# Windowed attention: values held in the array, probabilities streamed through it, and scores issued one head earlier

## The chip, the core and the metric

The kernel runs on one core of a Trainium2 chip. The metric is the device time of one execution in microseconds. The kernel before took 1198.11 us, the median of three runs (1193.68 to 1208.54). One more execution was recorded by the hardware profiler; every row below is from it.

The engines have short names: PE is TensorE (its weight loads are listed apart as PEld), DVE is VectorE, ACT is ScalarE, POOL is GpSimd, SP is the engine that issues most of the loads. Each takes its instructions strictly in the order of its own queue, and a wait on a semaphore holds everything behind it in that queue.

## The reference

One layer over 1024 latent tokens and 256 context tokens, of width 1024, in float32. A first projection gives queries (8 heads of 64), keys and values (2 groups, each shared by 4 query heads) and the input of a convolution branch. The attention works on blocks of 128 queries; each query reads, in one softmax, a learned sink, all 256 context keys, and the latent keys within 128 positions:

```
s_ctx = einsum("bqhgd,bkhd->bhgqk", qb, k_ctx) * scale
s_loc = where(valid, einsum("bqhgd,bkhd->bhgqk", qb, kb) * scale, -1e30)
p = softmax(concatenate([sink_col, s_ctx, s_loc], axis=-1))
o = einsum("bhgqk,bkhd->bqhgd", p[..., 1:1+n_ctx], v_ctx) + einsum("bhgqk,bkhd->bqhgd", p[..., 1+n_ctx:], vb)
```

Attention output and the convolution branch (31 taps, layer norm, SiLU) go through one output projection; then comes a gated MLP of hidden width 2816 with a width-3 convolution.

## The kernel before

The program runs in stages: modulation and input projections, then the attention (about 240 to 433 us of the span), then output projection and MLP. The change is within the attention.

**Groups, items, heads.** The attention runs over 16 groups (`NGRP`). Group n is query block i = n // 2 with key group g = n % 2, and holds 4 heads (`GQ`). Its keys are 2 context tiles and 3 latent tiles of 128; the first and last query block have 2 latent tiles. So a group has 5 items (key tiles), and groups 0, 1, 14 and 15 have 4: 76 items in all.

**What PE does, in its order** (the loop over `n` and `j` in the tensor block). At step (n, j) PE issues:
- `scores(n + 1, j)`, for j < 4: the scores of one head of the *next* group, 9 matmuls (6 for heads of the first and last query block), into one of two pairs of PSUM banks. `score_bank` alternates between the pairs, so the scores of head hh (counted over all groups) wait until the exponentials of head hh - 2 are done: `pe.wait_ge(exp_done, hh - 1)`.
- `turn(n, j)`: four transposes that turn item j's probabilities, one per head, into PSUM bank 4 or 5. At j = 0 it waits for all four exponentials of its own group.
- at j = 3 (`OUT_AT`), `turn_outputs(n - 1)`: two transposes of the finished outputs of the group before.
- `values(n, j - 1)`, behind the transposes: four float32 matmuls, one per head, with the turned probabilities (128x128) as weights and the values (128x64) moving, accumulated over the items in bank 6.

After the last step comes `values(n, m - 1)`. In groups 0 and 1 six late transposes of queries and keys (`turn_qk`) are put in; in groups 10 to 15 `beside` puts in small matmuls of the layer norm and the modulation.

**What ACT does.** At the start of group n it takes the exponential of the four sinks (which waits for DVE, L983). Then for each item j: copy the turned probabilities out of PSUM (`pt`, L989; three buffers, so it waits for `values` of three items back), and then `exps(n + 1, j)` (L920): the exponentials of the next group's head j, which read its scores and DVE's maximum and write the probabilities. Later come `output_high`, squares for the layer norm, and the placing of late queries and keys.

**What DVE does.** For each item j: `maxima(n + 1, j)` (L1182, L1185), and behind it a share of other work: in groups 1 to 9 the convolution's taps (L249 and others, 4 or 5 in a group), in groups 10 to 15 the layer norm. At j = 3 `output_low`. At the group's end it adds and inverts the four denominators (L1315, L1317), waits for the last `values`, and scales the outputs (L1322, `on`). Then it starts the next group with the sinks' arguments (L1267).

**POOL and SP** sum the second modulation's weights beside all this by DMA.

Of the kernel before, what the change touches and what calls it, by code (L numbers as in the profile page):

```python
# [18 lines left out]
ALU = mybir.AluOpType  # L19
# [3 lines left out]
P = 128  # L23
# [45 lines left out]
def build(nc, x, c, ctx, c_ctx, w_mod, b_mod, norm_mix_w, w_in, q_norm_w, k_norm_w, sink_logit,  # L69
# [3 lines left out]
    with es:  # L73
# [11 lines left out]
        oT, o_hi, o_lo, silu5 = sem("oT"), sem("o_hi"), sem("o_lo"), sem("silu5")  # L85
# [201 lines left out]
        on = at(15, "on", [P, GQ * HD])  # L287
        sqc = [at(kib, f"sqc{ct}", [P, T]) for ct, kib in enumerate((99, 103, 139, 77))]
# [46 lines left out]
        OUT_AT = lambda n: 4 if n == LN + 1 else 3  # L335
# [12 lines left out]
        with ExitStack() as s1:  # L348
# [8 lines left out]
            mod_mm, natw_done, ab_done = (sem1(n) for n in ("mod_mm", "natw_done", "ab_done"))  # L357
# [18 lines left out]
            pt_T, pt_out, pv_mm, on_done = (sem1(n) for n in ("pt_T", "pt_out", "pv_mm", "on_done"))  # L376
# [150 lines left out]
            def _(pe):  # L527
# [36 lines left out]
                def mod_item(k):  # L564
                    pe.wait_ge(wm_in[WM_SEM[k][0]], 16 * WM_SEM[k][1])
                    if k == 0:
                        pe.wait_ge(natw_done, 1)
# [40 lines left out]
                def turn_qk(it):  # L608
                    m, kind = items[it]
                    if it == 0:  # L610
                        pe.wait_ge(u_done, CTL)
                    if it >= IN_GROUPS:
                        pe.wait_ge(qkT_out, it)
                    elif it >= 2:
# [74 lines left out]

                def turn_outputs(n):  # L690
                    pe.wait_ge(on_done, n + 1)
                    if n == 0:
                        pe.wait_ge(qkT_out, len(items))
                    bank_read(n + 1)
                    for r in range(2):
                        last = pe.transpose(ps[:, 7, r * P:(r + 1) * P], on[:, r * P:(r + 1) * P], ident[:])
                    last.then_inc(oT, 1)

                def mean(n, hh):
                    pe.wait_ge(o_lo, n - 1)  # L700
                    pe.wait_ge(ln_sum, 3)
                    pe.wait_ge(ln_dve, CTL * hh) if hh else None
                    pe.matmul(ps[:, 7, :], meanw[:], sqc[0][:, half(hh)], start=True, stop=True).then_inc(ln_mm, 1)

                def variance(n, hh):
                    pe.wait_ge(ln_dve, 2 * CTL + hh)
                    pe.wait_ge(o_lo, n - 1)
# [37 lines left out]
                def bank_read(n):  # L745
                    if LN + 1 <= n <= LN + 3:
                        pe.wait_ge(ln_dve, 2 * CTL + n - LN - 1)
                    if n >= 2:
                        pe.wait_ge(o_lo, n - 1)
# [27 lines left out]
                for n in range(NGRP):  # L777
                    m = len(key_tiles(n // NG))
                    for j in range(m):
                        if (n, j) == (0, 0):  # L780
                            scores(1, 0)
                            scores(1, 1)
                        elif (n, j) != (0, 1) and n + 1 < NGRP and j < GQ:
                            scores(n + 1, j)
                        turn(n, j)
                        if n < 2 and j < 3:
# [3 lines left out]
                        if n and j == OUT_AT(n):  # L790
                            turn_outputs(n - 1)
# [4 lines left out]
                turn_outputs(NGRP - 1)  # L796
# [3 lines left out]
            def _(act):  # L800
# [122 lines left out]
                def output_high(n):  # L923
                    i, g = divmod(n, NG)
                    act.wait_ge(oT, n + 1)
                    act.activation(hx[:, 2 * g:2 * g + 2, 0, i * P:(i + 1) * P],
                                   ps[:, 7, 0:2 * P].rearrange("p (r q) -> p r q", r=2), ACT.Copy).then_inc(o_hi, 1)
# [52 lines left out]
                for n in range(NGRP):  # L980
# [3 lines left out]
                    for j in range(len(kts)):  # L984
# [7 lines left out]
                        if n and j == OUT_AT(n):  # L992
# [6 lines left out]
                        if n < 2 and j < 3:  # L999
# [8 lines left out]
            def _(dve):  # L1008
# [15 lines left out]
                def split_qkv(k):  # L1024
# [5 lines left out]
                                nat.unsqueeze(2).to_broadcast([P, KT, HD // 2, 2])).then_inc(natw_done, 1)  # L1030
# [157 lines left out]
                def output_low(n):  # L1188
# [3 lines left out]
                                      in0=ps[:, 7, 0:2 * P].rearrange("p (r q) -> p r q", r=2),  # L1192
# [70 lines left out]
                for n in range(NGRP):  # L1263
# [4 lines left out]
                    for j in range(len(kts)):  # L1268
# [42 lines left out]
                        if n and j == OUT_AT(n):  # L1311
                            output_low(n - 1)
                    dve.wait_ge(sexp_done, n + 1)
                    dve.wait_ge(exp_done, GQ * (n + 1))
                    dve.tensor_tensor(out=s[:, 2, :], in0=s[:, 2, :], in1=s[:, 3, :], op=ALU.add).then_inc(den_done, 1)  # L1315
                    dve.wait_ge(den_done, 2 * n + 1)
                    dve.reciprocal(s[:, 2, :], s[:, 2, :]).then_inc(den_done, 1)  # L1317
                    dve.wait_ge(den_done, 2 * n + 2)
# [3 lines left out]
                    dve.tensor_tensor(out=on[:].rearrange("p (h d) -> p h d", h=GQ),  # L1322
                                      in0=ps[:, 6, 0:GQ * HD].rearrange("p (h d) -> p h d", h=GQ),
                                      in1=s[:, 2, :].unsqueeze(2).to_broadcast([P, GQ, HD]), op=ALU.mult).then_inc(on_done, 1)
# [83 lines left out]
        with ExitStack() as s4:  # L1408
# [274 lines left out]
            def _(act):  # L1683
                def output_high(n):
                    i, g = divmod(n, NG)
                    act.wait_ge(oT, n + 1)
                    act.activation(hx[:, 2 * g:2 * g + 2, 0, i * P:(i + 1) * P],
                                   ps[:, 7, 0:2 * P].rearrange("p (r q) -> p r q", r=2), ACT.Copy).then_inc(o_hi, 1)
# [158 lines left out]
            def _(dve):  # L1847
                both = lambda b: ps[:, b:b + 2, :].rearrange("p b n -> p (b n)")
                def output_low(n):
# [3 lines left out]
                                      in0=ps[:, 7, 0:2 * P].rearrange("p (r q) -> p r q", r=2),  # L1853
# [389 lines left out]
```

## Time and profile before

| | us |
|---|---|
| median of 3 runs | 1198.11 |
| profiled execution | 1199.23 |
| its span, first to last instruction | 1197.4 |
| attention, groups 1 to 9 (256.2 to 363.7 of the span) | 107.5 |
| attention, groups 10 to 15 (363.7 to 432.7 of the span) | 69.0 |

The profiled execution is 1.8 us longer than its span and 1.1 us above the median. A row of the timeline tells the start, the length, the engine, the line, what is written and read, how many instructions are merged, and in brackets the idle time of the engine just before and what released it. Matmuls overlap in the array: a row's length runs from its first start to its last end, so the cost of a piece of PE work is read from start to start.

### The profile page before, as it was taken

The page shows a single profiled execution, that of the slowest core. Times are in us where ns is not written, and L with a number is a line of the kernel's source. Part 1 is how long each engine was busy: PE and PEld are TensorE (multiplying, and loading weights), DVE is VectorE, ACT ScalarE, POOL GpSimd, SP SyncE. Part 2 cuts the span into 40 slices and gives each one's busy share as a digit, 9 for nine tenths or more (in the row PEclk, how much of TensorE's full clock was granted, in tenths as well). Part 3 has the DMA queues.
Part 4 walks back from the last instruction along what each step waited for, and adds up shares of the span by engine and source line. Part 5 has one row for each costly group of instructions (what it writes and reads, how often), then busy time and mean ns, then how long its engine had stood idle before and what let it go on. Part 6 is the DMA issues. An engine that isn't in the chain of part 4 may idle for free.

```text
span 1197.4 us, 17074 instructions
## 1 busy us (share of the span) xinstructions
PE 1138.2 (95%) x5953; PEld 969.7 (81%) x5953; DVE 936.9 (78%) x1428; ACT 573.9 (48%) x981; POOL 290.2 (24%) x331
## 2 busy tenths in 40 slices
PE   7899999989898999998799999999999999999996
PEld 7778888889898887776688787878888878888885
DVE  1479988769897664469999999999999875867763
ACT  4362346756565765545444434344434444444441
POOL 2100011115455000002544545463600030000111
PEclk9999999979999999999899999999999999999998
DMA  9321555519999514212444453535333284443474
GB/s 368 132 76 62 128 102 110 114 64 223 251 264 256 151 53 158 106 69 89 155 162 152 146 175 123 175 123 175 123 122 105 88 298 159 115 115 96 119 165 69
DMA packets 103090, 171.77 MB, mean 143 GB/s; under 512 B 9322, under 2 KB 62690, under 8 KB 102004
## 3 DMA queue, kind: packets, MB, share of 16 engines
q1 hardware_dynamic: 82388, 104.70, 26.4%
q0 software_dynamic: 20640, 66.27, 23.5%
q8 instruction: 37, 0.61, 0.2%
q14 instruction: 25, 0.20, 0.1%
HBM read 112.21 MB, written 31.46 MB: 120 GB/s over the span
## 4 chain that ended last, share of the span: by engine, by line
PE 33%; DVE 16%; issue 8%; ACT 5%; DVEq 1%; ACTq 0%; POOL 0%
PE ps L1603 11%; PE ps L1653 6%; PE ps L1654 6%; PE ps L1655 6%; PE ps L1568 5%; DVE y L2016 4%; DVE w_op L1915 3%; DVE w_raw L1933 2%; DVE y L2012 2%; ACT w_op L1724 2%; ACT y L1804 2%; DVE u L2005 1%; DVE s_sum L1933 1%; ACT h_first L1717 0%; DVE scal L2047 0%
## 5 line engine op out<-in xcount | busy, mean ns | idle before, releaser
L1603 PE MATMUL ps<-t_op,w_op 128*128 128x512 f32 x1056 | 247.6, 390 | 3.2 <-DVE cv L2005 1.8
L1603 PEld LDWEIGHTS ps<-t_op,w_op 128*128 128x128 f32 x1056 | 197.6, 188 | 47.4 <-issue 4.3
L1603 PE MATMUL ps<-hx,w_op 128*128 128x512 f32 x792 | 192.4, 396 | 10.7 <-DVE u L2005 7.5
L1603 PEld LDWEIGHTS ps<-hx,w_op 128*128 128x128 f32 x792 | 150.8, 191 | 45.0 <-DVE u L2005 6.5
L1724 ACT ACTIVATE w_op<-w_raw 128x512 fp32r<-128x512 f32 x132 | 80.0, 623 | 199.5 <-DVE w_raw L1933 190.8
L1653 PE MATMUL ps<-dnh,ah 128*128 128x512 f32 x308 | 120.0, 390 | 1.6 <-DVE dnl L2023 1.6
L1655 PE MATMUL ps<-dnh,al 128*128 128x512 f32 x308 | 119.8, 389 | 0.0
L1654 PE MATMUL ps<-dnl,ah 128*128 128x512 f32 x308 | 119.8, 389 | 0.0
L1915 DVE TENSOR_TENSOR w_op<-w_raw,w_op 128x512 fp32r<-128x512 f32 x132 | 101.4, 782 | 10.0 <-ACT w_op L1724 8.2
L1824 ACT ACTIVATE ah<-hid 128x512 fp32r<-128x512 f32 x77 | 48.6, 632 | 116.7 <-PE ps L1655 112.7
L2023 DVE TENSOR_TENSOR al<-hid,ah 128x512 fp32r<-128x512 f32 x77 | 53.3, 692 | 48.8 <-ACT ah L1824 48.0
L686 PE MATMUL ps<-vraw,pt 128*128 128x64 f32 x608 | 80.4, 278 | 8.6 <-ACT pt L989 8.6
L2161 POOL DMA_DIRECT2D wd<-in_w_down x44 | 32.1, 730 | 228.3 <-DVE h_first L1904 158.1
L686 PEld LDWEIGHTS ps<-vraw,pt 128*128 128x128 f32 x608 | 76.2, 197 | 12.2 <-ACT pt L989 9.3
L1568 PE MATMUL ps<-wo_op,hx 128*128 128x512 f32 x336 | 79.4, 392 | 0.3 <-PEq L348 0.3
L1568 PEld LDWEIGHTS ps<-wo_op,hx 128*128 128x128 f32 x336 | 62.4, 188 | 14.1 <-issue 1.1
L1653 PEld LDWEIGHTS ps<-dnh,ah 128*128 128x128 f32 x308 | 57.8, 188 | 14.5 <-DVE dnl L2023 2.4
L1655 PEld LDWEIGHTS ps<-dnh,al 128*128 128x128 f32 x308 | 57.8, 188 | 12.0
L1654 PEld LDWEIGHTS ps<-dnl,ah 128*128 128x128 f32 x308 | 57.8, 188 | 11.9
L1182 DVE TENSOR_REDUCE scal<-ps 128x1 f32<-128x640 f32 (+1 forms) x64 | 50.3, 785 | 19.8 <-PE ps L659 10.4
L2167 POOL TENSOR_TENSOR wd<-wd 128x256 f32<-128x256 f32 x44 | 45.3, 1029 | 71.4 <-DMA wd<-in_w_down 69.7
L920 ACT ACTIVATE p<-ps,scal,msq 128x640 f32<-128x640 f32 (+1 forms) x60 | 51.8, 864 | 18.4 <-DVE scal L1185 16.1
(287 smaller groups left out, 2393.3 us busy)
## 6 DMA issues: line engine op xcount, KB each, us to landing
w_raw<-in_w_up SPq DMA_DIRECT2D x44, 512.0 KB, 5.0
wm<-in_w_mod SPq DMA_DIRECT2D x32, 512.0 KB, 6.1
sums<-wm POOLq DMA_DIRECT2D x32, 512.0 KB, 8.4
wd<-in_w_down POOLq DMA_DIRECT2D x44, 256.0 KB, 3.3
w_down_sums<-wd POOLq DMA_DIRECT2D x44, 256.0 KB, 2.8
dn_raw<-w_down_sums SPq DMA_DIRECT2D x44, 256.0 KB, 2.6
hid_scratch<-hid SPq DMA_DIRECT2D x20, 512.0 KB, 4.2
hid<-hid_scratch POOLq DMA_DIRECT2D x20, 512.0 KB, 5.4
```

What stands on the lines that cost most here:

```text
L686: last = pe.matmul(ps[:, 6, hl * HD:(hl + 1) * HD], pt[:, it % NPT, hl * P:(hl + 1) * P], vraw[:, kts[j], g, :], start=(j == 0 and hl == 0 ...
L920: act.activation(probs(n)[:, hl, 0:w], score_ap(hh, w), ACT.Exp, scale=msq[:, CT + n // NG, GQ * (n % NG) + hl:GQ * (n % NG) + hl + 1], bi ...
L1182: dve.reduce_max(s[:, 0, hl:hl + 1], score_ap(hh, w), axis=AX.X, negate=True).then_inc(max_done, 1)
L1568: last = pe.matmul(ps[:, b + hh, :], a, wo_half(k, lo, hh), start=(k == 0 and v == 0 and lo == 0), stop=(k == KT - 1 and v == 1))
L1603: last = pe.matmul(bank_of(p, s), w_op[p][w][:, k, :], rows_of(p, k, v), start=(start and k == 0 and w == 0 and v == 0), stop=(k == KH - 1 ...
L1653: pe.matmul(o, ah[b][:, c_], dnh[b][:], start=start, stop=False, skip_group_check=True)
L1654: pe.matmul(o, ah[b][:, c_], dnl[b][:], start=False, stop=False, skip_group_check=True)
L1655: return pe.matmul(o, al[b][:, c_], dnh[b][:], start=False, stop=(i == NK2 - 1), skip_group_check=True)
L1724: act.activation(w_op[p][0][:], w_part(s, p), ACT.Copy).then_inc(up_hi, 1)
L1824: act.activation(ah[n % 3][:], down_rows(p, i), ACT.Copy).then_inc(dn_hi, 1)
L1915: dve.tensor_tensor(out=w_op[p][1][:], in0=w_part(s, p), in1=f(w_op[p][0][:]), op=ALU.subtract).then_inc(up_lo, 1)
L2023: dve.tensor_tensor(out=lo[n % 3][:], in0=src, in1=f(hi[n % 3][:]), op=ALU.subtract).then_inc(dn_split, 1)
```

## The change

- **Values.** `values` holds the values (128x64) as weights and lets the probabilities move: two matmuls for each item instead of four, each with the probabilities of two heads (256 columns), the one into partitions 0 to 63 and the other into 64 to 127 of bank 6. The outputs so come out turned, and `turn_outputs` goes.
- **Denominators.** As the outputs now have the queries along the free axis, the inverted denominators must be turned too: `denominators(n)`, at j = 3 (4 in group 11) ahead of `turn(n, j)`, multiplies each head's inverted denominators, repeated to 64 columns of weights, with the identity (128 columns moving), four float32 matmuls into bank 7. ACT copies them to `r_den` behind the exponentials of that step. DVE adds and inverts the denominators at j = 1 instead of at the group's end, and scales the outputs with `r_den`, still at the end of the group.
- **Outputs.** `output_high` (now j = 1) and `output_low` (now j = 2) read `on` from SBUF.
- **Scores.** At step (n, j) PE issues the scores of head 4(n + 1) + j + 1 instead of 4(n + 1) + j: those of head j + 1 of the next group, and at j = 3 those of head 0 of the group after next. The order on ACT and DVE, the two pairs of banks and the wait in `scores` stay.
- The last three late transposes of queries and keys move to (1, 1), (1, 2) and (2, 1).

```diff
@@ values, denominators (tensor)
                     pe.wait_ge(pt_out, it + 1)
+                    heads = pt[:, it % NPT, :].rearrange("p (r two q) -> p r two q", r=2, two=2)
+                    for v in range(2):
+                        last = pe.matmul(ps[v * HD:(v + 1) * HD, 6, 0:2 * P], vraw[:, kts[j], g, :], heads[:, :, v, :],
+                                         start=(j == 0), stop=(j == len(kts) - 1))
+                    last.then_inc(pv_mm, 1)
+
+                def denominators(n):
+                    pe.wait_ge(den_done, 2 * n + 2)
+                    pe.wait_ge(qkT_out, IN_GROUPS + sum(1 for g_, _ in ITEMS_AT if g_ <= n))
+                    if n:
+                        pe.wait_ge(den_out, n)
+                    bank_read(n)
                     for hl in range(GQ):
-                        last = pe.matmul(ps[:, 6, hl * HD:(hl + 1) * HD], pt[:, it % NPT, hl * P:(hl + 1) * P], vraw[:, kts[j], g, :],
-                                         start=(j == 0 and hl == 0), stop=(j == len(kts) - 1), skip_group_check=True)
-                    last.then_inc(pv_mm, 1)
-
-                def turn_outputs(n):
...
-                    for r in range(2):
-                        last = pe.transpose(ps[:, 7, r * P:(r + 1) * P], on[:, r * P:(r + 1) * P], ident[:])
-                    last.then_inc(oT, 1)
+                        r, v = divmod(hl, 2)
+                        last = pe.matmul(ps[v * HD:(v + 1) * HD, 7, r * P:(r + 1) * P], st[n % 2][:, 2, hl:hl + 1].to_broadcast([P, HD]), ident[:],
+                                         start=True, stop=True)
+                    last.then_inc(den_T, 1)
@@ the loop (tensor)
                         if (n, j) == (0, 0):
                             scores(1, 0)
-                            scores(1, 1)
-                        elif (n, j) != (0, 1) and n + 1 < NGRP and j < GQ:
-                            scores(n + 1, j)
+                        hh = GQ * (n + 1) + j + 1
+                        if j < GQ and hh < GQ * NGRP:
+                            scores(*divmod(hh, GQ))
+                        if j == DEN_AT(n):
+                            denominators(n)
                         turn(n, j)
-                        if n < 2 and j < 3:
+                        if (n, j) in ITEMS_AT:
                             turn_qk(turned)
                             turned += 1
                         beside(n, j)
-                        if n and j == OUT_AT(n):
-                            turn_outputs(n - 1)
                         if j:
                             values(n, j - 1)
                     values(n, m - 1)
                 row_sums(0)
-                turn_outputs(NGRP - 1)
                 row_sums(1)
@@ the loop (scalar)
                         if n + 1 < NGRP and j < GQ:
                             exps(n + 1, j)
-                        if n and j == OUT_AT(n):
+                        if j == DEN_AT(n):
+                            act.wait_ge(den_T, n + 1)
+                            if n:
+                                act.wait_ge(on_done, n)
+                            act.activation(r_den[:], ps[:, 7, 0:2 * P], ACT.Copy).then_inc(den_out, 1)
+                        if n and j == 1:
                             output_high(n - 1)
@@ the group's end (vector)
-                        if n and j == OUT_AT(n):
+                        if n and j == 2:
                             output_low(n - 1)
...
                     dve.wait_ge(pv_mm, first_item[n + 1])
+                    dve.wait_ge(den_out, n + 1)
                     if n:
-                        dve.wait_ge(oT, n)
...
+                        dve.wait_ge(o_lo, n)
+                    dve.tensor_tensor(out=on[:], in0=ps[:, 6, 0:2 * P], in1=r_den[:], op=ALU.mult).then_inc(on_done, 1)
```

## Rows read from the trace of the kernel before

**Rows 1.** The page: busy us, share of the span, instructions of an engine.
```profile
PE 1138.2 (95%) x5953; PEld 969.7 (81%) x5953; DVE 936.9 (78%) x1428; ACT 573.9 (48%) x981; POOL 290.2 (24%) x331
```
**Rows 2.** Busy time by stretch (length; PE, PEld, DVE, ACT, POOL; clock, DMA).
```profile
256.20:363.70 107.50, 98.56 (x848) 96.03 (x847) 95.73 (x168) 64.09 (x137) 55.59 (x54) 0.98 0.88 216
363.70:432.70 69.00, 65.77 (x539) 61.98 (x539) 50.91 (x105) 46.96 (x95) 15.20 (x15) 0.98 0.69 182
```
**Rows 3.** The timeline of DVE: the scaling that ends groups 0, 1, 12, 15.
```profile
255.83 0.42 DVE L1322 TENSOR_TENSOR on<-ps,scal 128x256 f32<-128x256 f32 x1 [1.12 <-PE ps L686]
...
267.95 0.42 DVE L1322 TENSOR_TENSOR on<-ps,scal 128x256 f32<-128x256 f32 x1
...
402.33 0.42 DVE L1322 TENSOR_TENSOR on<-ps,scal 128x256 f32<-128x256 f32 x1
...
432.33 0.42 DVE L1322 TENSOR_TENSOR on<-ps,scal 128x256 f32<-128x256 f32 x1 [0.67 <-PE ps L686]
```
**Rows 4.** The timeline from the start of group 9: PE and ACT.
```profile
349.97 0.37 PE L646 MATMUL ps<-kTc,hx 128*128 128x256 f32 x1
...
350.92 0.62 PE L674 MATMUL ps<-ident,p 128*128 128x128 f32 x4
...
351.30 0.36 PE L646 MATMUL ps<-kTc,hx 128*128 128x256 f32 x1
...
351.58 0.60 ACT L989 ACTIVATE pt<-ps 128x512 f32<-128x512 f32 x1 [0.59 <-PE ps L674]
...
352.25 0.63 PE L674 MATMUL ps<-ident,p 128*128 128x128 f32 x4
352.29 0.89 ACT L920 ACTIVATE p<-ps,scal,msq 128x640 f32<-128x640 f32 x1
...
352.72 1.00 PE L686 MATMUL ps<-vraw,pt 128*128 128x64 f32 x8
...
353.07 0.19 ACT L920 ACTIVATION_READ_ACCUMULATOR p<-ps,scal,msq 128x1 f32 x1
...
353.53 0.36 PE L646 MATMUL ps<-kTc,hx 128*128 128x256 f32 x1
```
**Rows 5.** The timeline of group 2: scores that waited for an exponential.
```profile
271.09 0.19 ACT L920 ACTIVATION_READ_ACCUMULATOR p<-ps,scal,msq 128x1 f32 x1
...
271.33 0.39 PE L646 MATMUL ps<-kTc,hx 128*128 128x256 f32 x1 [0.16 <-ACT p L920]
```
**Rows 6.** The timeline of group 1: ACT's copy and exponential back to back.
```profile
259.21 0.60 ACT L989 ACTIVATE pt<-ps 128x512 f32<-128x512 f32 x1
...
259.69 0.90 ACT L920 ACTIVATE p<-ps,scal,msq 128x640 f32<-128x640 f32 x1
```
**Rows 7.** The timeline: two output transposes, one float32 matmul of 512 columns.
```profile
357.17 0.38 PE L696 MATMUL ps<-ident,on 128*128 128x128 f32 x2
...
417.59 1.02 PE L717 MATMUL ps<-diag,ones 128*128 128x512 f32 x2
```
**Rows 8.** One line's instructions: durations (ns min/median/max) of that float32 matmul.
```profile
L717 PE MATMUL ps<-diag,ones x4: 592/594/595, 417.6 to 420.8; 128*128 128x512 f32 x4
```
**Rows 9.** The timeline: scores with six matmuls, and the transposes behind them.
```profile
402.94 0.36 PE L646 MATMUL ps<-kTc,hx 128*128 128x256 f32 x1
...
403.56 0.61 PE L674 MATMUL ps<-ident,p 128*128 128x128 f32 x4
```
**Rows 10.** The timeline: PE's long waits at the ends of groups 4, 9.
```profile
301.00 1.10 PE L686 MATMUL ps<-vraw,pt 128*128 128x64 f32 x8 [1.39 <-ACT pt L989]
...
362.18 1.10 PE L686 MATMUL ps<-vraw,pt 128*128 128x64 f32 x8 [2.00 <-ACT pt L989]
```
**Rows 11.** Busy time by stretch of 2 us; PE's clock stands behind POOL.
```profile
302.00:304.00 2.00, 2.00 (x14) 2.00 (x13) 1.45 (x3) 0.21 (x1) 1.70 (x2) 0.61 1.06 256
304.00:306.00 2.00, 2.00 (x12) 2.00 (x11) 1.28 (x4) 1.47 (x3) 0.26 (x1) 0.53 1.07 285
...
364.00:366.00 2.00, 2.00 (x11) 2.00 (x11) 1.56 (x3) 0.83 (x3) 0.53 (x1) 0.50 1.03 309
```

More of the change, by code:

```diff
@@ L287, in build @@
         on = at(15, "on", [P, GQ * HD])
+        r_den = at(116, "r_den", [P, GQ * HD])
         sqc = [at(kib, f"sqc{ct}", [P, T]) for ct, kib in enumerate((99, 103, 139, 77))]
@@ L334, in build @@
         LN = 10
-        OUT_AT = lambda n: 4 if n == LN + 1 else 3
+        DEN_AT = lambda n: 4 if n == LN + 1 else 3
+        ITEMS_AT = [(0, 0), (0, 1), (0, 2), (1, 1), (1, 2), (2, 1)]
         def out_rows(k, v):
@@ L356, in build @@
             xn_done, xT, xT_lo, xT_out = sem1("xn_done"), sem1("xT"), sem1("xT_lo"), sem1("xT_out")
-            mod_mm, natw_done, ab_done = (sem1(n) for n in ("mod_mm", "natw_done", "ab_done"))
+            mod_mm, ab_done = sem1("mod_mm"), sem1("ab_done")
             h_mod, h_hi, h_lo = sem1("h_mod"), sem1("h_hi"), sem1("h_lo")
@@ L375, in build @@
             arg_done, sexp_done, den_done = (sem1(n) for n in ("arg_done", "sexp_done", "den_done"))
-            pt_T, pt_out, pv_mm, on_done = (sem1(n) for n in ("pt_T", "pt_out", "pv_mm", "on_done"))
+            pt_T, pt_out, pv_mm, den_T = (sem1(n) for n in ("pt_T", "pt_out", "pv_mm", "den_T"))
+            den_out = sem1("den_out")
             ln_mm, ln_act, ln_dve, ln_sum = (sem1(n) for n in ("ln_mm", "ln_act", "ln_dve", "ln_sum"))
@@ L566, in mod_item @@
                     if k == 0:
-                        pe.wait_ge(natw_done, 1)
+                        pe.wait_ge(silu_done, 3)
                     for j in range(2 * KT):
@@ L613, in turn_qk @@
                         pe.wait_ge(qkT_out, it)
+                        if ITEMS_AT[it - IN_GROUPS][0]:
+                            pe.wait_ge(den_out, ITEMS_AT[it - IN_GROUPS][0])
                     elif it >= 2:
@@ L706, in variance @@
                     pe.wait_ge(ln_dve, 2 * CTL + hh)
-                    pe.wait_ge(o_lo, n - 1)
+                    pe.wait_ge(den_out, n)
                     pe.wait_ge(ln_sum, 6 + 3 * hh)
@@ L924, in output_high @@
                     i, g = divmod(n, NG)
-                    act.wait_ge(oT, n + 1)
+                    act.wait_ge(on_done, n + 1)
                     act.activation(hx[:, 2 * g:2 * g + 2, 0, i * P:(i + 1) * P],
-                                   ps[:, 7, 0:2 * P].rearrange("p (r q) -> p r q", r=2), ACT.Copy).then_inc(o_hi, 1)
+                                   on[:].rearrange("p (r q) -> p r q", r=2), ACT.Copy).then_inc(o_hi, 1)
                 def squared(hh, ct):
@@ L998, in _ @@
                             k_high(NK - 1)
-                        if n < 2 and j < 3:
+                        if (n, j) in ITEMS_AT:
                             place(placed)
@@ L1029, in _ @@
                 dve.tensor_copy(natw[:].rearrange("p k (r two) -> p k r two", two=2),
-                                nat.unsqueeze(2).to_broadcast([P, KT, HD // 2, 2])).then_inc(natw_done, 1)
+                                nat.unsqueeze(2).to_broadcast([P, KT, HD // 2, 2])).then_inc(silu_done, 1)
                 norms(0)
@@ L1310, in _ @@
                             wo_split_low(dve, WO_LOW[n, j])
-                        if n and j == OUT_AT(n):
+                        if n and j == 2:
                             output_low(n - 1)
[L1313 to L1318, printed above, removed]
+                        if j == 1:
+                            dve.wait_ge(sexp_done, n + 1)
+                            dve.wait_ge(exp_done, GQ * (n + 1))
+                            dve.tensor_tensor(out=s[:, 2, :], in0=s[:, 2, :], in1=s[:, 3, :], op=ALU.add).then_inc(den_done, 1)
+                            dve.wait_ge(den_done, 2 * n + 1)
+                            dve.reciprocal(s[:, 2, :], s[:, 2, :]).then_inc(den_done, 1)
                     dve.wait_ge(pv_mm, first_item[n + 1])
+                    dve.wait_ge(den_out, n + 1)
                     if n:
-                        dve.wait_ge(oT, n)
-                    dve.tensor_tensor(out=on[:].rearrange("p (h d) -> p h d", h=GQ),
-                                      in0=ps[:, 6, 0:GQ * HD].rearrange("p (h d) -> p h d", h=GQ),
-                                      in1=s[:, 2, :].unsqueeze(2).to_broadcast([P, GQ, HD]), op=ALU.mult).then_inc(on_done, 1)
+                        dve.wait_ge(o_lo, n)
+                    dve.tensor_tensor(out=on[:], in0=ps[:, 6, 0:2 * P], in1=r_den[:], op=ALU.mult).then_inc(on_done, 1)
                 modulation()
@@ L1685, in output_high @@
                     i, g = divmod(n, NG)
-                    act.wait_ge(oT, n + 1)
+                    act.wait_ge(on_done, n + 1)
                     act.activation(hx[:, 2 * g:2 * g + 2, 0, i * P:(i + 1) * P],
-                                   ps[:, 7, 0:2 * P].rearrange("p (r q) -> p r q", r=2), ACT.Copy).then_inc(o_hi, 1)
+                                   on[:].rearrange("p (r q) -> p r q", r=2), ACT.Copy).then_inc(o_hi, 1)
                 output_high(NGRP - 1)
```

14 lines of the change are left out of this document (4 added, 10 removed).

## The prediction

> **What bounds the kernel now.** The page of busy shares comes first: PE is busy 95% of the span [rows 1], so work taken from PE could count, if PE is what the attention waits for. The busy time by stretch says whether it is: in groups 1 to 9 PE is busy 98.6 us of 107.5 and DVE 95.7, in groups 10 to 15 PE 65.8 of 69.0 and DVE 50.9 [rows 2]. So PE leads, DVE is close behind it up to group 9, and ACT has time to spare. The timeline of DVE gives the pace: groups 2 to 12 take 402.33 - 267.95 = 134.4 us, 12.2 each; group 1 takes 12.1 and groups 13 to 15 together 30.0 [rows 3].
>
> The timeline of one group start, read from start to start, gives the pieces [rows 4]. Scores (S): 350.92 - 349.97 = 0.95 us. Transposes (T): 351.30 - 350.92 = 0.38, or 0.47 when values follow. Values (V): 353.53 - 352.72 = 0.81, 0.90 with what T gives up. A group of five items is 4 S + 5 (T + V) + the two transposes of outputs, some 0.2 (half a T; their row is 0.38 end to end [rows 7]) = 3.8 + 6.4 + 0.2 = 10.4 us. The rest, up to 12.2, is waiting.
>
> The chain behind a head of scores is in the same rows. T starts at 350.92, ACT's copy 0.66 later at 351.58. Copy and exponential back to back start 0.48 apart [rows 6]. The exponential starts at 352.29 and its sum is read out by 353.07 + 0.19: 0.97 [rows 4]. Scores that wait for it start 0.05 after that read-out (271.28 to 271.33) [rows 5].
>
> **What the change does to the order.** Two pairs of banks hold scores, so head hh waits for the exponential of head hh - 2. Before, at step (n, j), PE asked for head j of the next group, that is for exponential j - 2, made a step or two ago. Now it asks for head j + 1, for exponential j - 1, and ACT makes that one only behind its copy of the item that PE turned just before. No third pair of banks is added. The profile shows that nothing is left to win at this place: scores two heads on already wait for that exponential in group 2 [rows 5], and in group 9 they start at 353.53, 0.27 after its end at 353.26 [rows 4]. Moving them ahead of T and V of the step cannot start them earlier; it puts T and V, which today run while the exponential runs, behind the wait. Queued behind that wait on PE are the transposes, for which ACT's copy waits, and behind the copy stands the next exponential: a ring S, T, copy, exponential, S of 0.95 + 0.66 + 0.48 + 0.97 + 0.05 = 3.11 us for a step, against 0.95 + 1.28 = 2.23 of PE work.
>
> **The new PE work.** V: two float32 matmuls of 256 columns. One of 512 columns is two rows of 594 ns that end 1.02 us after the first start [rows 7, 8], so 0.43 for a pass, about 0.21 for 256 columns: four passes, 0.87 us, against 0.90 now. Nothing in this trace writes 64 partitions at a time; free of cost is one end, four passes that do not follow closely (0.165 of latency each, 0.594 - 0.43) the other, 1.5 us. I take 0.87, the pass of the nearest row. Denominators (D): four matmuls of 128 columns, eight passes of 0.107: 0.86 us; free at one end, 2.2 at the other. The transposes of outputs, 0.2, go.
>
> **A group of five items after**, from the end of the last V of the group before: S(1) 0, T0 0.95, copy 1.61, exponential 2.09 to 3.06. PE is free at 1.33 and waits. S(2) 3.11, T1 4.06, V0 hidden in the next wait; copy 4.72, exponential 5.20 to 6.17. S(3) 6.22, T2 7.17, V1 hidden; copy 7.83, exponential 8.31 to 9.28. Head 0 of the group after next 9.33, D 10.28, T3 11.15; copy 11.81, exponential 12.29, r_den behind it at about 13.17, the copy of item 4 at 13.44 to 14.04; the last V 14.1 to 15.0. The same walk with the old order gives S, T, S, T, V and then S again at 3.56, the 353.53 - 349.97 of the trace [rows 4].
>
> So groups 2 to 12: 11 x 15.0 - 134.4 = +30.6 us. Group 1 (no fifth item) 13.4 against 12.1: +1.3. Groups 13 to 15, whose new heads have scores of 0.62 [rows 9], walk to 13.3 and 12.1, and group 15 takes 8.2 + 0.86: 34.5 against 30.0, +4.5. Group 0 gains D and about one wait of 0.9, +2 rounded. Sum +38 us.
>
> **Costed at nothing, and the cover.** DVE's work of 10.6 us a group (95.7 / 9) fits into 15.0, so its maxima, taps and moved denominators end before ACT asks; if the groups did come down to 11, DVE would be what they wait for. The scaling stays as it is, and output_high on ACT stands behind the exponential of head 1 with 1.6 us before the next copy. r_den is in the walk. The late transposes of queries and keys go into waits. POOL's and SP's transfers issue the same and get more time. The end of the stage loses two transposes, 0.2, inside the rounding. Later stages are PE work behind the attention and shift whole.
>
> **The sum** is against the profiled execution, 1199.2: 1199.2 + 38 = 1237, which against the median of the runs, 1.1 lower, is the same to a microsecond. I put **1238**.
>
> **Rivals.**
>
> *The columns run side by side.* If the two halves of V, and those of D, run at once in the array, V is 0.43 and D 0.43; for it speaks that they write different partitions, against it that no row shows two passes at once. The ring does not shrink, since V lies in its waits; D and the last V do: the group walks to 14.1. 11 x 14.1 - 134.4 = +20.7, and with about 4 for the others **1224**. The Trainium skill, TensorEngine Tiling (Array Packing), Tiling Modes, states that different tiles can load weights and multiply in parallel, and that a change of tiling mode drains the engine; by the first rule the sum would be this one, by the second it would lie nearer the dear end. No run here shows either. With V and D free the group still walks to 13.2: +11, about 1211. So the sign does not hang on this price.
>
> *The clock falls.* After waits of PE of 1.39 and 2.00 us [rows 10] its granted clock was at or near half, 1.2 GHz of 2.4, for some 3.4 us [rows 11]; the new wait from 1.33 to 3.11 lies between them. In such a stretch one S of the ring takes twice 0.95 and a T some 0.2 more: about 1.1 us a group, in 13 groups 14: **1252**. Against it: the values' passes now stream four times the columns. The same size on the sum has V and D at their dear ends: some 2 us a group, 1264.
>
> *The waits do not bind, and it is faster.* The place is the scores at (n, 1) to (n, 3). If the exponential two heads back were done when PE arrives, at 1.33 and not at 3.06, then DVE would find its scores ready at the group's start and DVE's work would set groups 1 to 9: 10.6 + 0.2 against 11.9, -11 us; groups 10 to 15 save 28 items x 0.47 less 6 x 0.23 for D on PE, some 12, of which I count 10. 1199 - 21 = **1178**, not slower. It needs the copy and the exponential of item 0 within 0.4 us of T0's start; the rows have 2.1.
>
> *No change.* The wait is partly taken back at the group's end, where today's groups lose 1.8 us: DVE's backlog there is gone after. The walk has the end at ACT, but if it came out 2 us shorter the time would be about **1205**.
>
> **How the numbers follow.** Forecast 1238: 0.47. Side by side, 1224: 0.16. Clock or dear passes, 1252 to 1264: 0.17. Waits that do not bind, 1178: 0.12. No change, 1205: 0.08. The range from 1207 to 1265 leaves out the faster case, half of no change and a little above: 0.2. Two per cent is about what a measurement of this kernel tells from no change; slower starts at 1222. Above it lie the forecast but for 0.02, the clock and half of side by side: 0.70. Faster, under 1174, is the larger part of the waits that do not bind, with passes cheaper than taken there: 0.07. The rest is within: 0.23.
>
> **What would show it.** Right: scores at (n, 1) to (n, 3) that start 0.05 us after an exponential's read-out, with idle PE ahead of them of about 1.8, 0.9 and 0.9 us; groups 2 to 12 of 15 us by DVE's scaling; PE's share down, DVE idle on PE; V at 0.87 from start to start. Wrong: V at 0.45, D at 0.45 (side by side); a clock under 1.00 in most groups; groups of 11 us with DVE busy throughout, which would mean that the scores found their banks free.

## The result, and the profile after

The change made the kernel slower: 1241.57 us median of four executions (1237.22 to 1244.70) against 1196.36 for the kernel before, a ratio of 1.0367 with an interval of 1.0328 to 1.0407. The forecast was 1238. The profiled execution took 1239.98 us, with a span of 1238.2 against 1197.4: 40.8 us more, where the sum said 38. In every ratio below, an execution more than 1.5% above the fastest of its kernel is left out, which concerns one of the kernel lead_only.

The page of the kernel after, first part: busy us, share of the span and instructions of each engine, to be held against [rows 1].

```profile
PE 1143.9 (92%) x5745; PEld 926.6 (75%) x5745; DVE 927.8 (75%) x1428; ACT 576.7 (47%) x997; POOL 293.4 (24%) x331
```

PE's share went from 95% to 92% with 208 instructions fewer, in a longer span. The engine that led now waits. Where, the timeline of DVE tells: the scaling that ends groups 0, 1, 12 and 15, which answers to [rows 3].

```profile
254.93 0.42 DVE L1334 TENSOR_TENSOR on<-ps,r_den 128x256 f32<-128x256 f32 x1 [3.21 <-ACT r_den L1002]
268.24 0.42 DVE L1334 TENSOR_TENSOR on<-ps,r_den 128x256 f32<-128x256 f32 x1 [3.22 <-PE ps L692]
...
442.54 0.41 DVE L1334 TENSOR_TENSOR on<-ps,r_den 128x256 f32<-128x256 f32 x1
...
475.37 0.42 DVE L1334 TENSOR_TENSOR on<-ps,r_den 128x256 f32<-128x256 f32 x1 [2.12 <-PE ps L692]
```

Groups 2 to 12 take 442.54 - 268.24 = 174.3 us, against 134.4 before and 165.0 in the walk. The attention ends 43.0 us later (475.37 against 432.33); 2.2 of these come back behind it.

The waits of the kernel after, from 240 to 490 us (engine, line, what it waited for: us in total, times, longest), show the ring (scores, transposes, copy, exponential, and scores again) from three of its sides:

```profile
ACT pt L995 <- PE ps L679: 93.4, 61, 4.2
...
DVE on L1334 <- PE ps L692: 55.0, 13, 7.5
...
PE ps L651 <- ACT p L926: 42.8, 41, 2.4
```

PE's scores wait for exponentials 41 times, 42.8 us, where they waited 3 times and 1.4 us before; ScalarE's copies wait for the transposes behind those scores; VectorE waits for the values at the end of the group. Group 10 shows one turn of it after the other, in the timeline of PE and ACT (start, duration, instruction, idle time before it):

```profile
397.39 0.39 PE L651 MATMUL ps<-kTc,hx 128*128 128x256 f32 x1
...
398.36 0.62 PE L679 MATMUL ps<-ident,p 128*128 128x128 f32 x4
...
399.02 0.60 ACT L995 ACTIVATE pt<-ps 128x512 f32<-128x512 f32 x1 [0.78 <-PE ps L679]
399.52 0.88 ACT L926 ACTIVATE p<-ps,scal,msq 128x640 f32<-128x640 f32 x1
...
400.29 0.20 ACT L926 ACTIVATION_READ_ACCUMULATOR p<-ps,scal,msq 128x1 f32 x1
...
400.54 0.38 PE L651 MATMUL ps<-kTc,hx 128*128 128x256 f32 x1 [1.55 <-ACT p L926]
...
402.07 0.65 PE L692 MATMUL ps<-pt,vraw 128*64 128x256 f32 x4
...
403.69 0.39 PE L651 MATMUL ps<-kTc,hx 128*128 128x256 f32 x1 [0.97 <-ACT p L926]
...
406.85 0.39 PE L651 MATMUL ps<-kTc,hx 128*128 128x256 f32 x1 [0.97 <-ACT p L926]
...
407.92 0.66 PE L704 MATMUL ps<-ident,scal 128*64 128x128 f32 x8
...
408.50 0.66 PE L679 MATMUL ps<-ident,p 128*128 128x128 f32 x4
409.09 0.65 PE L692 MATMUL ps<-pt,vraw 128*64 128x256 f32 x4
...
410.56 0.38 ACT L1002 ACTIVATE r_den<-ps 128x256 f32<-128x256 f32 x1
410.82 0.61 ACT L995 ACTIVATE pt<-ps 128x512 f32<-128x512 f32 x1
...
411.48 0.65 PE L692 MATMUL ps<-pt,vraw 128*64 128x256 f32 x4 [0.57 <-ACT pt L995]
412.06 0.39 PE L651 MATMUL ps<-kTc,hx 128*128 128x256 f32 x1
```

The scores of this group start at 0, 3.15, 6.30 and 9.46 us (3.15 a step; the walk had 3.11), each 0.05 behind the end of a read-out (400.49, 400.54). ScalarE's copy of item 4 starts at 13.43 (walk 13.44) and the last V at 14.09 (14.1). Between them D starts 0.25 later than in the walk (10.53, walk 10.28) and ends level with it, and at the end the walk parts from the trace: the last V takes 0.58 to the next instruction, not 0.87, and the group ends at 14.67 instead of 15.0.

The other difference is the clock. Busy time by stretch (length; PE, PEld, DVE, ACT, POOL; PE's granted clock, DMA, GB/s) of groups 2 to 12, of most of group 6, and of group 10:

```profile
268.50:442.90 174.40, 135.63 (x897) 92.39 (x896) 108.64 (x207) 83.45 (x185) 74.67 (x68) 0.88 0.77 193
329.80:348.50 18.70, 15.90 (x82) 10.58 (x81) 9.70 (x20) 7.24 (x16) 10.04 (x10) 0.63 1.02 253
397.90:412.50 14.60, 10.54 (x81) 7.25 (x81) 8.63 (x17) 7.13 (x16) 2.86 (x3) 1.00 1.02 281
```

Group 10 has 1.00 and takes 14.67; group 6 has 0.63 and takes 18.7. Groups 3, 5, 6, 7 and 8 lie below 1.00 (0.79, 0.89, 0.63, 0.89, 0.64), the other six at 1.00.

### The profile page after: what moved, and what is told of

It is laid out like the page before. It is cut to its first block, busy times and chain, and to the rows that moved or that the text cites. A ratio compares the mean times of both kernels' runs of the same rounds, so it can differ in the third digit from the quotient of the medians.

```text
span 1238.2 us, 16692 instructions
## 1 busy us (share of the span) xinstructions
PE 1143.9 (92%) x5745; PEld 926.6 (75%) x5745; DVE 927.8 (75%) x1428; ACT 576.7 (47%) x997; POOL 293.4 (24%) x331
## 4 chain that ended last, share of the span: by engine, by line
PE 41%; DVE 11%; issue 5%; ACT 4%; DVEq 0%; ACTq 0%; POOL 0%
PE ps L1613 19%; PE ps L1665 5%; PE ps L1663 5%; PE ps L1664 5%; PE ps L1578 5%; DVE y L2026 2%; DVE w_op L1925 2%; DVE y L2022 1%; DVE w_raw L1943 1%; ACT y L1814 1%; ACT w_op L1734 1%; DVE u L2015 1%; DVE s_sum L1943 1%; ACT h_first L1727 0%; DVE xt L1883 0%
## 5 line engine op out<-in xcount | busy, mean ns | idle before, releaser
L995 ACT ACTIVATE pt<-ps 128x512 f32<-128x512 f32 x76 | 45.3, 598 | 93.5 <-PE ps L679 93.4
L1578 PEld LDWEIGHTS ps<-wo_op,hx 128*128 128x128 f32 x336 | 62.4, 188 | 14.1 <-issue 1.1
L1665 PEld LDWEIGHTS ps<-dnh,al 128*128 128x128 f32 x308 | 57.8, 188 | 11.9
L651 PE MATMUL ps<-kTc,hx 128*128 128x256 f32 x64 | 25.7, 401 | 43.1 <-ACT p L926 42.8
L651 PEld LDWEIGHTS ps<-kTc,hx 128*128 128x128 f32 x64 | 12.6, 197 | 69.6 <-ACT p L926 64.5
L692 PE MATMUL ps<-pt,vraw 128*64 128x256 f32 x304 | 54.9, 448 | 5.8 <-ACT pt L995 5.5
```

Of the source, the lines that this page charges most:

```text
L692: last = pe.matmul(ps[v * HD:(v + 1) * HD, 6, 0:2 * P], vraw[:, kts[j], g, :], heads[:, :, v, :], start=(j == 0), stop=(j == len(kts) - 1))
L995: act.activation(pt[:, it % NPT, :], ps[:, 4 + it % 2, :], ACT.Copy).then_inc(pt_out, 1)
L1578: last = pe.matmul(ps[:, b + hh, :], a, wo_half(k, lo, hh), start=(k == 0 and v == 0 and lo == 0), stop=(k == KT - 1 and v == 1))
L1665: return pe.matmul(o, al[b][:, c_], dnh[b][:], start=False, stop=(i == NK2 - 1), skip_group_check=True)
```

## The experiments

The theory: the further lead alone makes the loss, by the ring of scores, transposes, copy and exponential, and what the ring doesn't explain is the granted clock, which falls in the waits. The rival is that the new value and denominator matmuls cost it. Beside these, one kernel asks whether the two column halves of V run side by side, and three ask what it takes to open the ring. Eight kernels were run, each beside the kernel before on the same chip.

### old_lead: the scores at their old steps

```
-                        hh = GQ * (n + 1) + j + 1
-                        if j < GQ and hh < GQ * NGRP:
-                            scores(*divmod(hh, GQ))
+                            scores(1, 1)
+                        elif (n, j) != (0, 1) and n + 1 < NGRP and j < GQ:
+                            scores(n + 1, j)
```

> The changed kernel with one thing undone: scores are issued at the old steps (scores(n + 1, j) at step (n, j)); values, denominators, outputs as changed. Theory (the ring of scores, transposes, copy, exponential, made by the further lead, costs the time): the ring is gone, PE work of a five-item group is 4 x 0.95 + 5 x (0.56 + 0.58) + 0.6 = 10.1 us and DVE's 10.6, groups 2 to 12 take 11.2 to 12, time 1185 to 1200 us. Rival (the new values, denominators and the moved outputs cost the time): groups stay near 15 us, time above 1225.

Measured: 1199.65 us against 1199.78, ratio 1.0007 (0.9988 to 1.0026). All the rest of the change together is worth nothing, neither way. Groups 2 to 12 by stretch, in the same columns as above, in the kernel before and then in this one:

```profile
268.00:402.40 134.40, 123.87 (x1040) 119.58 (x1039) 115.10 (x206) 81.46 (x173) 67.27 (x65) 0.97 1.01 250
```

```profile
265.10:401.20 136.10, 118.16 (x897) 83.52 (x895) 112.79 (x207) 84.70 (x185) 70.24 (x68) 0.97 0.95 239
```

PE has 118.2 us of work here, where it had 123.9. So the new values and denominators do take some 5.7 us off PE, and the time doesn't follow. By the scaling, groups 2 to 8 are 3.9 us shorter than in the kernel before (78.4 against 82.3), and groups 9 to 12 are 5.6 longer (57.7 against 52.1). Group 11 alone takes 16.9 us (370.19 to 387.07), where it took 13.7: there the denominators wait for VectorE, which still reads the layer norm's means in the bank that they write.

```profile
382.95 1.12 PE L704 MATMUL ps<-ident,scal 128*64 128x128 f32 x8 [2.94 <-DVE cacc L1208]
```

What makes the other three of these groups longer was not tested. It follows that the slowdown is the lead's, and that values at fault fall as a cause.

### lead_only: the kernel before, with the further lead alone

```
-                            scores(1, 1)
-                        elif (n, j) != (0, 1) and n + 1 < NGRP and j < GQ:
-                            scores(n + 1, j)
+                        hh = GQ * (n + 1) + j + 1
+                        if j < GQ and hh < GQ * NGRP:
+                            scores(*divmod(hh, GQ))
```

> The kernel before with one thing changed: scores one head further ahead; values, outputs as before. Theory: the ring of 3.1 us a step is there, PE waits 1.8, 0.9 and 0.5 to 0.9 us ahead of the scores of steps 1 to 3; without the denominators a five-item group walks to 14.1, time about 1223, with clock falls as in the changed kernel up to 1237. Rival (values and denominators): as before, 1196.

Measured: ratio 1.0498 (1.0424 to 1.0571), from executions of 1253.59, 1256.08 and 1271.21 us: dearer than expected, and dearer than the whole change. The profiled one took 1274.31 and is not among them, so its trace tells where the time goes and not how much it is. Its groups 2 to 12:

```profile
276.20:474.20 198.00, 175.68 (x1042) 168.00 (x1041) 114.72 (x207) 79.91 (x173) 63.84 (x64) 0.71 0.67 170
```

The ring is there (the scores of step 1 in groups 2, 3 and 4 wait 2.40, 1.55 and 1.59 us for the exponential), and the granted clock is 0.71 over eleven groups, where the kernel after has 0.88. Whether that is the miss, the next but one kernel had to show.

### filled: the kernel after, with matmuls that nobody reads in the waits

```
+                        if 0 < n < NGRP - 3 and j < 3:
+                            for _ in range(6 if j == 0 else 3):
+                                pe.matmul(ps[:, 4 + (first_item[n] + j + 1) % 2, :], identr[:], kTc[:, 0].rearrange("p v k -> p (v k)"), start=True, stop=True)
```

> The changed kernel with matmuls added that nobody reads (512 columns of the context keys against the identity, 6 behind step 0 and 3 behind steps 1 and 2 of groups 1 to 12, into the bank of transposes that stands free), so that PE does not idle in the ring's waits. Theory on the clock: the granted clock stays at 1.00 in groups 2 to 12, groups 3 and 5 to 8 come down from 15.6 to 18.9 us to 14.7, and the time falls by about 12 us to 1229. Rival (the lower clock is hidden in the waits and the long groups have another cause): clock at 1.00 and the groups as long as before, 1241; if the fillers themselves delay the scores, above 1245.

Measured: 1232.95 us, ratio 1.0263 (1.0241 to 1.0286). With more work on PE the kernel is 1.0% faster than the kernel after. Groups 2 to 12:

```profile
269.10:432.70 163.60, 153.13 (x1028) 104.28 (x1026) 113.50 (x207) 83.25 (x185) 69.07 (x68) 1.00 0.83 206
```

163.6 us at a clock of 1.00, against 174.3 at 0.88: 10.7 us less in the profiled execution (8.6 us by the medians, some 12 by the ratios). Groups 3 to 9 all take 14.66 or 14.67. In the five groups whose clock had fallen in the kernel after the difference is 12.2 us, and that is what the falls cost; groups 10 to 12, which had 1.00 there too, are 1.5 us longer with the added matmuls. The ring without the falls is thus 162.1 to 163.6 us; the walk said 165.0.

### lead_filled: the same matmuls in lead_only

The lines added are those of filled, the lead is that of lead_only.

> The kernel before with the further lead alone (lead_only, 1263.65), and in groups 1 to 12 the same matmuls that nobody reads as in filled, put where TensorE waits: six in the first step of a group, three in each of the next two. First theory: lead_only came out 26 to 40 us above its walk because the granted clock fell in its waits (0.71 over groups 2 to 12) and stayed down. Then the clock is 0.98 or more over groups 2 to 12, a group takes 14.6 to 15.3 us, groups 2 to 12 take 160 to 170 us against 198.0, and the time is 1218 to 1236. Rival: the 64-column value matmuls or the output transposes stand in the ring and make each step longer by themselves; then groups take 16 us or more at full clock, groups 2 to 12 over 176 us, and the time stays above 1242.

Measured: 1231.30 us, ratio 1.0302 (1.0252 to 1.0351); its slowest execution, 1239.66, lies below the fastest of lead_only. Groups 2 to 12:

```profile
267.84:428.40 160.56, 156.20 (x1174) 138.60 (x1173) 113.92 (x208) 79.27 (x173) 66.46 (x64) 1.00 0.83 210
```

At full clock the lead alone costs 160.6 - 134.4 = 26.2 us in these groups, which take 14.6 us each; the walk for this kernel said 14.1. What lead_only had above that, some 2% of the time by the two ratios, is the clock. Why the clock falls deeper with the old values (64 columns a matmul) than with the new (256) no run here shows.

### serial_v: both value matmuls into the same 64 partitions

```
-                        last = pe.matmul(ps[v * HD:(v + 1) * HD, 6, 0:2 * P], vraw[:, kts[j], g, :], heads[:, :, v, :],
-                                         start=(j == 0), stop=(j == len(kts) - 1))
+                        last = pe.matmul(ps[0:HD, 6, 2 * P * v:2 * P * (v + 1)], vraw[:, kts[j], g, :], heads[:, :, v, :],
+                                         start=(j == 0 and v == 0), stop=(j == len(kts) - 1), skip_group_check=True)
```

> The kernel after with both value matmuls of an item written to the same 64 partitions of the bank (second half of it in other columns) instead of one to each half of the partitions; the outputs are then not those of the reference, the number and size of the matmuls is the same. First theory: the two matmuls of an item run side by side because they hold different columns of the array; in the same columns they run one after the other, and two items back to back, 1.08 us for their eight records in the kernel after, take 1.7 to 2.0. In the ring of five to six steps V lies in TensorE's waits except once or twice a group, so a group gets 0.4 to 0.8 us longer and the time is 1247 to 1262. Rival: a matmul of this kind lasts 0.12 us a pass whatever columns it holds; then two items stay at 1.0 to 1.15 us and the time at 1236 to 1246.

This kernel leaves half of the outputs' partitions unwritten, so only its time counts. Measured: one execution of 1245.38 us. One item alone, then two items back to back and what follows them, in the timeline of PE of serial_v, and then two items of the kernel after, all at a clock of 1.00:

```profile
422.87 1.08 PE L692 MATMUL ps<-pt,vraw 128*64 128x256 f32 x4
...
425.62 1.94 PE L692 MATMUL ps<-pt,vraw 128*64 128x256 f32 x8
427.49 0.38 PE L651 MATMUL ps<-kTc,hx 128*128 128x256 f32 x1
```

```profile
474.24 1.08 PE L692 MATMUL ps<-pt,vraw 128*64 128x256 f32 x8
475.25 1.12 PE L752 MATMUL ps<-sums,ones 128*128 128x512 f32 x2
```

Eight records end after 1.94 us in one half of the partitions and after 1.08 when the two matmuls of an item go to different halves. The second item adds 0.86 us in the one (1.94 less the 1.08 of a single item) and 0.43 in the other (1.08 less the 0.65 of a single item in group 10 above). Same matmuls, same sizes: in different halves they run side by side. The Trainium skill, TensorEngine Tiling (Array Packing), Key Properties, has it that different tiles can execute weight loads and matmuls in parallel; the trace agrees, 0.43 against 0.86. A group at full clock takes 15.1 us where it took 14.66, as was expected. The time still came out below the expected 1247: the clock held better in this one execution (0.97 from group 2 to 11, against 0.87 in the kernel after).

### exp_first: the exponential ahead of the copy on ScalarE

```
                             act.wait_ge(pv_mm, it - NPT + 1)
+                        if n + 1 < NGRP and j < GQ:
+                            exps(n + 1, j)
                         act.activation(pt[:, it % NPT, :], ps[:, 4 + it % 2, :], ACT.Copy).then_inc(pt_out, 1)
-                        if n + 1 < NGRP and j < GQ:
-                            exps(n + 1, j)
```

> The changed kernel with one thing moved: on ACT the exponential of the next group's head stands ahead of the copy of the turned probabilities of the same step, not behind it. Theory: the exponential then no longer waits for the transposes of its own step, the ring opens, scores find their banks free, and groups 2 to 12 come down to DVE's work and PE's, 10.6 to 11.2 us: time 1175 to 1190 us, below both kernels. Rival (two pairs of banks alone bind the further lead, wherever the exponential stands): groups stay above 14 us, time above 1225.

Measured: 1208.58 us, ratio 1.0079 (1.0048 to 1.0111). Most of the loss is gone with one instruction moved, but the time does not come down to the 1175 to 1190 expected, and groups 2 to 12 take 13.2 us each, not 10.6 to 11.2. Its waits from 240 to 450 us:

```profile
ACT p L926 <- DVE scal L1196: 41.2, 46, 3.8
...
DVE on L1334 <- PE ps L692: 30.7, 14, 3.4
PE ps L651 <- ACT p L926: 23.1, 22, 2.3
```

The ring opened where it was cut and closed again one engine further: the exponential now waits for VectorE's maximum. The expectation had counted ScalarE's order as the only tie. VectorE makes the maximum of a head at the old step, behind the taps, and at a group's start behind the scaling that ends the group before.

### max_first: the maxima one head further ahead too

To exp_first this adds, on VectorE and ScalarE:

```
+                        if n == 0 and j == 0:
+                            maxima(1, 0)
+                        if j < GQ and GQ * (n + 1) + j + 1 < GQ * NGRP:
+                            maxima(*divmod(GQ * (n + 1) + j + 1, GQ))
                         if n + 1 < NGRP and j < GQ:
-                            maxima(n + 1, j)
...
+                        if j == 0:
+                            act.wait_ge(arg_done, n + 1)
+                            act.activation(st[n % 2][:, 3, :], st[n % 2][:, 3, :], ACT.Exp).then_inc(sexp_done, 1)
```

with the last two lines (the exponential of the sinks) taken from ahead of the group's first step.

> The kernel after, with ScalarE's exponentials ahead of its copies (as in exp_first) and, new, VectorE's maxima one head further ahead as well (at step j the maximum of the head whose scores TensorE makes in that step), and the sinks' exponential behind the first copy of the group. First theory: what exp_first left over was VectorE in the ring of scores, maximum, exponential, scores (its exponentials waited 41.2 us for maxima, TensorE's scores 23.1 us for exponentials). With the maximum made early those two waits fall below 10 us each, groups 1 to 9 take 10.6 to 11.3 us instead of 11 to 12.9, groups 2 to 12 take 128 to 138 us against 145.3 in exp_first, and the time is 1180 to 1197. Rival: the steps of exp_first were already paced by VectorE's or TensorE's amount of work and not by the ring; then groups 1 to 9 stay near 12 us, groups 2 to 12 near 145, and the time stays at 1203 to 1212.

Measured: 1196.97 us, ratio 1.0006 (0.9986 to 1.0026). Waits of the exponentials for maxima fell from 41.2 to 17.6 us, not below 10 as expected, those of the scores for exponentials from 23.1 to 5.9, and groups 2 to 12 took 127.3 us: 7 less than in the kernel before. Then nearly all of the gain was lost at one place, in the timeline of DVE and ACT:

```profile
390.75 0.41 DVE L1338 TENSOR_TENSOR on<-ps,r_den 128x256 f32<-128x256 f32 x1
...
407.85 1.06 ACT L305 ACTIVATE wo_op<-wo_raw 128x1024 fp32r<-128x1024 f32 x1 [10.67 <-DMA sums<-wm]
...
412.22 0.42 DVE L1338 TENSOR_TENSOR on<-ps,r_den 128x256 f32<-128x256 f32 x1 [2.06 <-PE ps L692]
```

Group 12 ends at 390.75, 11.6 us ahead of the kernel before, and group 13 takes 21.5 us: ScalarE's first split of the output weights waits 10.7 us for the last transfer that adds up the modulation. That transfer comes at its own pace: in the kernel before, the first split started at 408.92 and did not wait.

### max_first_late: the splits of the output weights later

```
-        WO_HIGH = {(13, 2): 0, (14, 1): 1, (14, 3): 2, (15, 1): 3}
-        WO_LOW = {(13, 3): 0, (14, 2): 1, (15, 2): 2, (15, 3): 3}
+        WO_HIGH = {(14, 2): 0, (14, 3): 1, (15, 1): 2, (15, 2): 3}
+        WO_LOW = {(14, 3): 0, (15, 0): 1, (15, 2): 2, (15, 3): 3}
```

> max_first with the first splits of the output weights later: ScalarE's at (14, 2), (14, 3), (15, 1), (15, 2) instead of (13, 2), (14, 1), (14, 3), (15, 1), VectorE's behind them at (14, 3), (15, 0), (15, 2), (15, 3). First theory: in max_first groups 0 to 12 ended at 390.75, 11.6 us ahead of the kernel before, and the gain was lost at one place, where ScalarE's first split waited 10.7 us for the last transfer of the modulation sums (it began at 407.85). With that wait behind most of the attention, attention ends at 420 to 424 instead of 432.1 and the time is 1184 to 1192, faster than the kernel before. Rival: the weights and sums are wanted at the end of attention anyway, so the 10 us come back as a wait behind the attention (the splits late for the output product, or the row sums waiting for the transfer), and the time stays at 1193 to 1200.

Measured: 1189.96 us against 1200.25, ratio 0.9925 (0.9896 to 0.9955). Groups 12 and 15 end so:

```profile
391.71 0.42 DVE L1338 TENSOR_TENSOR on<-ps,r_den 128x256 f32<-128x256 f32 x1
...
421.13 0.42 DVE L1338 TENSOR_TENSOR on<-ps,r_den 128x256 f32<-128x256 f32 x1 [1.49 <-PE ps L692]
```

The attention ends 11.2 us ahead of the kernel before, and the span is 13.0 us shorter (1184.4 against 1197.4). The rival, that the ten microseconds come back behind the attention, falls. This kernel is faster than both, by 0.75% than the kernel before, with the change's further lead in it. How much of that is the lead's is not shown: no run has the new orders on ScalarE and VectorE with the scores at their old steps.

## Why the prediction came out as it did

**The ring: right, in place and size.** Scores one head further ahead wait for an exponential that ScalarE makes only behind a copy of an item that PE turns after those scores. Predicted step 3.11 us, measured 3.15; predicted waits 1.8, 0.9, 0.9, measured 1.55, 0.97, 0.97 (the trace counts a wait from the end of the row before it; by the transposes' cost of 0.38 from start to start, as the walk has it, the first is 1.80). Shown by old_lead (the loss is the lead's alone), by lead_filled (the lead alone makes it) and by exp_first (most of it goes when the order on ScalarE is turned).

**The price of V and D: wrong.** The step that failed is the one that took four passes one after the other, 0.87 for V and 0.86 for D. The two column halves run at once: a further V adds 0.43, as serial_v shows by its opposite, and one between other work takes 0.58 to the next start. D takes 0.58 between its neighbours. For D nothing followed: the scores ahead of it started 0.13 us later than in the walk and took 1.07 instead of 0.95 to its start, so T3 stands at 11.11 in the group against 11.15. V gave back 0.29 us once a group, where it ends the group. This was the first rival's mechanism, and its time of 1224 was still wrong: it took 0.43 off the group for D and as much for the last V, where the group became 0.3 shorter in all, and it had the clock at nothing too.

**The clock: wrong to leave out, and wrongly sized.** The forecast had it at nothing and gave it to a rival as 1.1 us in each of 13 groups. Measured, it falls in five of groups 2 to 12 and costs 1 to 4 us in each, 12.2 together against the same groups of filled. That the rival's 14 is near is luck: it counted one S and one T in a slow stretch of every group, and in group 6 the clock stays down for most of the group, where every link of the ring that is PE's gets longer (S 1.77 us, T ahead of V 1.00).

**So the sum is nearer than its steps, and that is partly luck.** For groups 2 to 12: walk 165.0, less 2.9 (14.67 a group instead of 15.0, with small differences in three), plus 12.2 for the clock, is 174.3. The other parts: group 0 came out 0.9 us shorter where 2 more were put down (the clock was low there in both kernels, but from 250 to 255 us it was 1.00 in the kernel after and 0.53 in the kernel before); group 1 took 13.31, walk 13.4; groups 13 to 15 took 32.8, walk 34.5. Added to the walk's 38.4 these give -2.9, -0.1, +9.3 and -1.7: 43.0 at the end of the attention, less the 2.2 that come back behind it. The step "later stages shift whole" is off by that. It comes back in the MLP's first product, 418.4 us instead of 421.2; in the profiles of these ten kernels, none of which changes that stage, it takes 418.4 to 421.2, so the 2.2 need no cause in the change. The clock's 12.2 were missing from the sum, and the rest of it was about 10 too high: a right ring, and two errors that nearly cancel.

**The waits that do not bind: wrong as put, right in what it asked for.** This rival needed copy and exponential within 0.4 us of T0. No part of the change does that; max_first_late does something like it, by taking copy and maximum out of the ring, and is faster by 0.75%, some 9 us, and not by the rival's 21: the exponentials still wait 18.0 us for maxima. (Of these 21, the 11 for groups 1 to 9 are a slip: 9 times 11.9 - 10.8 is 10.)

## What to carry to other kernels

A lead on one engine alone can close a ring, as here, where it cost 3 to 5%; the loss went only when the other engines of the ring were given the lead too. So follow the awaited result back through each engine's order, and see whether something stands ahead of it that hangs on the waiting instruction. Price such a ring by its links and not by busy time, and take the clock's falls into it wherever a new wait is put into a stretch in which PE was always busy. When a stage does get faster, look for what arrives at its own pace, here a transfer that the next stage's preparation wanted.

## What the runs showed of the hardware

Two float32 matmuls of 64 output partitions each, in different halves, run side by side: 0.43 us for a pair of 256 columns, 0.86 in the same half. Where work of 64 columns of weights follows work of 128, or the reverse, about 0.1 us goes: T to V is 0.56 to 0.59 us, where it was 0.47 to the old values, and V takes 0.59 to T but 0.49 to D, which has 64 columns as V has. In group 15 of the kernel after, where both stand:

```profile
469.75 0.65 PE L692 MATMUL ps<-pt,vraw 128*64 128x256 f32 x4
470.34 0.66 PE L679 MATMUL ps<-ident,p 128*128 128x128 f32 x4
470.92 0.65 PE L692 MATMUL ps<-pt,vraw 128*64 128x256 f32 x4
471.41 0.61 PE L704 MATMUL ps<-ident,scal 128*64 128x128 f32 x8
```

The granted clock adds to the cost of the waits behind which it falls. In groups 2 to 12 of the kernel after the ring costs 27.7 us at full clock (174.3 - 12.2 - 134.4) and the falls 12.2 more. Matmuls that nobody reads, put into the waits, made the kernel after 1.0% faster and lead_only some 2%. The busy time by stretch of 2 us in group 6 of the kernel after, ahead of the fall and behind it:

```profile
331.00:333.00 2.00, 0.48 (x4) 0.48 (x5) 2.00 (x4) 1.46 (x3) 1.77 (x1) 1.00 1.09 223
...
335.00:337.00 2.00, 1.33 (x6) 1.33 (x7) 1.34 (x4) 0.92 (x3) 0.00 (x0) 0.50 0.87 268
```

The clock goes from its upper to its lower level (2.4 to 1.2 GHz) behind a stretch in which PE was busy 0.48 us of 2. The wait there is 1.56 us. Group 10 has a wait of 1.55 and stays at 1.00; what makes the one fall and not the other stays open.
